# One-hots for four tokens at a time, their weighting on GpSimd, in a hybrid decoder step with a product-key expert layer

## The edit

For each quad VectorE makes two instructions on 128x512 in place of eight on 128x128: both one-hots of four tokens, by comparing `asc_p` repeated four times with the four columns of `picks_t` repeated 128 times. GpSimd then multiplies `one1` in place with the weights and only then reports the quad ready to TensorE (`ones`). GpSimd's products stand in its program before the fetches and the low half of each half step; `quads_upto` says up to which quad, two beyond the last one that TensorE multiplies before that step's second half.

```diff
--- before.py
+++ after.py
@@ -1555,11 +1555,9 @@
 
             for n in range(GBLOCKS * QUADS):
                 dve.wait_ge(ff["gate_mm"], n + 1)
-                for j in range(4):
-                    c = 4 * n + j
-                    ts(one2[n % HOT][:, j, :], asc_p, picks_t[:, 1, c:c + 1], None, ALU.is_equal)
-                    last = ts(one1[n % HOT][:, j, :], asc_p, picks_t[:, 0, c:c + 1], picks_t[:, 2, c:c + 1], ALU.is_equal, ALU.mult)
-                last.then_inc(ff["ones"], 1)
+                tt(out=one1[n % HOT][:], in0=bc(asc_p, 1, 4), in1=bc(picks_t[:, 0, 4 * n:4 * n + 4], 2, PK), op=ALU.is_equal)
+                tt(out=one2[n % HOT][:], in0=bc(asc_p, 1, 4), in1=bc(picks_t[:, 1, 4 * n:4 * n + 4], 2, PK), op=ALU.is_equal)\
+                    .then_inc(sx["equal"], 1)
                 if n % QUADS % 2 and n >= HOT:
                     dots(dve, NT, 1)
             dots(dve, NT + 1, PICKS)
@@ -1572,6 +1570,18 @@
                 pool.wait_ge(w_used, k - 1)
                 nc.gpsimd.tensor_tensor(out=w_lo[:, k % 2], in0=raw(k)[:], in1=w_hi[:, k % 2].bitcast(F32),
                                         op=ALU.subtract).then_inc(w_lo_ready, 1)
+            def quads_upto(step):
+
+                step -= 2 * GATE_X0
+                part = 2 * GATE_X
+                return 0 if step < 0 else min(GBLOCKS * QUADS, QUADS * (step // part) + PRE_AFTER[2 * (step % part) + 1] + 2)
+
+            def weigh_ones(n):
+
+                few_wait(pool, "equal", n + 1)
+                nc.gpsimd.tensor_tensor(out=one1[n % HOT][:], in0=one1[n % HOT][:], in1=bc(picks_t[:, 2, 4 * n:4 * n + 4], 2, PK),
+                                        op=ALU.mult).then_inc(ff["ones"], 1)
+
             pool.sem_inc(ff["gate_mm"], HOT)
             for s in range(2):
                 pool.sem_inc(gate_out[s], 16)
@@ -1579,6 +1589,8 @@
             lo_u(pool, 0, 0)
             for x in range(XS):
                 for s in range(2):
+                    for n in range(quads_upto(2 * x + s - 1), quads_upto(2 * x + s)):
+                        weigh_ones(n)
                     for m in FETCH_X[2 * x + s]:
                         fetch(pool, m)
                     if s == 0 or x + 1 < XS:
@@ -1602,7 +1614,7 @@
         few = {"x_in": (x_in[0], 32), "xg_in": (x_in[1], 32), "idx": (gates_act, 2), "dot": (l2_sq, 2 * BH), "act": (l2_rows, 2 * BH),
                "coef": (rope_var, NT), "sum": (l2_done, 2 * BH + 1), "ychunk": (ext_ready, 3 * BH), "yact": (ext_state, 3 * BH),
                "ydve": (conv_done, 3 * BH), "yturn": (qk_turned, 2 * NT), "yadd": (qkt_ready, 2 * NT),
-               "held": (rope_rs, 1)}
+               "held": (rope_rs, 1), "equal": (dl["vm"], BH)}
         sx = {n: s_ for n, (s_, _) in few.items()}
 
         def few_wait(eng, name, n):
```

## What the kernel has to compute

```python
        i1 = jnp.take_along_axis(top_i[:, :, 0], best_c // PEER_TOPK, axis=-1)
        i2 = jnp.take_along_axis(top_i[:, :, 1], best_c % PEER_TOPK, axis=-1)
        experts = i1 * PEER_KEYS + i2
        gate = jax.nn.softmax(best_s, axis=-1)
        pre = jnp.einsum('td,thkd->thk', xt, expert_u[experts]).astype(jnp.float32)
        act = jax.nn.gelu(pre, approximate=False)
        return jnp.einsum('thk,thkd->td', (gate * act).astype(xt.dtype), expert_v[experts])
```

## Baseline

| what | value |
|---|---|
| time, median of 3 (lowest to highest) | 2309.12 us (2304.73 to 2314.86) |
| profiled execution: its time, its span | 2308.13 us, 2306.3 us |
| busy of the span: TensorE, VectorE, ScalarE, GpSimd | 2050.8, 1583.5, 771.7, 1159.3 us |
| second one-hot line (L1561): first to last start | 1266.8 to 1558.9 us |
| busy in 1350 to 1400 us: TensorE, VectorE, ScalarE, GpSimd | 42.49, 50.00, 18.32, 18.86 us |
| busy in 1600 to 1640 us: TensorE, VectorE, ScalarE, GpSimd | 40.00, 20.22, 12.23, 35.31 us |

### Its profile

The page is one execution under the profiler, slowest core; times in us unless marked ns, Lnnn a source line. Parts: engine busy times, 40 slices in busy tenths (PEclk is TensorE's granted clock), DMA queues, the critical chain, the costliest instruction groups (busy, mean ns, idle before and its releaser), DMA issues.

```text
span 2306.3 us, 34698 instructions
## 1 busy us (share of the span) xinstructions
PE 2050.8 (89%) x12706; PEld 1908.5 (83%) x12706; DVE 1583.5 (69%) x3094; ACT 771.7 (33%) x1228; POOL 1159.3 (50%) x632
## 2 busy tenths in 40 slices
PE   5999878786768897999998888889989999999998
PEld 5989744575748896998888887889979999999998
DVE  2478443344433202779986999994469999999996
ACT  3223133323221323444444334333323333333332
POOL 2336000031113232477676343437788888888884
PEclk9999787988958898999999999999989999999999
DMA  5664354243523254477778567769979998999894
GB/s 183 214 224 158 133 160 160 66 164 156 190 76 122 85 230 166 145 243 225 233 236 272 214 237 263 257 239 367 364 273 315 320 318 309 309 319 313 313 325 139
DMA packets 176598, 520.95 MB, mean 226 GB/s; under 512 B 15153, under 2 KB 86065, under 8 KB 170705
## 3 DMA queue, kind: packets, MB, share of 16 engines
q1 hardware_dynamic: 136560, 290.94, 36.7%
q0 software_dynamic: 36864, 134.23, 17.5%
q10 hardware_dynamic: 3056, 94.24, 10.7%
HBM read 456.81 MB, written 128.49 MB: 254 GB/s over the span
## 4 chain that ended last, share of the span: by engine, by line
DVE 42%; PE 40%; issue 6%; POOL 4%; DMA 4%; ACT 4%; SPq 0%; ACTq 0%; DVEq 0%; PEldq 0%; POOLq 0%
DVE acc_g L1883 10%; DVE act_l L1867 9%; PE bank L2241 6%; PE bank L2242 6%; PE bank L2243 6%; DVE one L1561 6%; DVE one L1560 5%; DVE rows_g L1731 3%; POOL u_lo L1706 3%; PE twin L2241 2%; PE twin L2243 2%; PE twin L2242 2%; PE twin L492 1%; PE bank L511 1%; DMA w_raw<-wpq 1%
## 5 line engine op out<-in xcount | busy, mean ns | idle before, releaser
L1706 POOL TENSOR_TENSOR u_lo<-u_raw,u_hi 128x1024 fp32r<-128x1024 f32 x128 | 316.4, 2472 | 330.4 <-ACT u_hi L1686 329.8
L2241 PE MATMUL bank<-hn_hi,u_hi 128*128 128x416 f32 x1024 | 374.6, 366 | 33.4 <-POOL u_lo L1706 32.5
L1911 POOL TENSOR_TENSOR v_lo<-v_raw,v_hi 128x1024 fp32r<-128x1024 f32 x128 | 336.6, 2631 | 70.4 <-ACT v_hi L1836 69.2
L2242 PE MATMUL bank<-hn_lo,u_hi 128*128 128x416 f32 x1024 | 363.6, 355 | 0.0
L2243 PE MATMUL bank<-hn_hi,u_lo 128*128 128x416 f32 x1024 | 362.1, 354 | 0.0
L1883 DVE SCALAR_TENSOR_TENSOR acc_g<-rows_g,coef,acc_g 128x1024 f32<-128x1024 f32 x127 | 289.9, 2282 | 17.1 <-DMA rows_g<-ev,idx_g 16.6
L2242 PE MATMUL bank<-a_lo,v_hi 128*128 128x416 f32 x768 | 269.1, 350 | 0.0
L2241 PE MATMUL bank<-a_hi,v_hi 128*128 128x416 f32 x768 | 269.1, 350 | 0.0
L2243 PE MATMUL bank<-a_hi,v_lo 128*128 128x416 f32 x768 | 269.0, 350 | 0.0
L2241 PEld LDWEIGHTS bank<-hn_hi,u_hi 128*128 128x128 f32 x1024 | 196.0, 191 | 49.1 <-POOL u_lo L1706 46.3
L1867 DVE TENSOR_TENSOR act_l<-act_l,gin 128x416 f32<-128x416 f32 x128 | 229.2, 1791 | 0.6 <-DMA act_l<-acts_dram 0.5
(11 more groups left out here) (414 smaller groups left out, 4629.3 us busy)
## 6 DMA issues: line engine op xcount, KB each, us to landing
u_raw<-eu SPq DMA_DIRECT2D x128, 512.0 KB, 4.9
v_raw<-ev SPq DMA_DIRECT2D x128, 512.0 KB, 4.7
k_s<-kc ACTq DMA_DIRECT2D x29, 1104.0 KB
v_s<-vc ACTq DMA_DIRECT2D x29, 1104.0 KB
acts_dram<-act_c SPq DMA_DIRECT2D x128, 208.0 KB, 3.9
gates_dram<-gst ACTq DMA_DIRECT2D x8, 3328.0 KB, 12.3
gin<-gates_dram SPq DMA_DIRECT2D x32, 832.0 KB, 8.1
act_l<-acts_dram SPq DMA_DIRECT2D x64, 416.0 KB, 5.6
```

What stands on the lines that cost most here:

```text
L1706: nc.gpsimd.tensor_tensor(out=u_lo[s][:], in0=u_raw[2 * (x % 2) + s][:], in1=u_hi[s][:].bitcast(F32), op=ALU.subtract).then_inc(dn["ulo"], 1)
L1911: nc.gpsimd.tensor_tensor(out=v_lo[f % 4][:], in0=v_raw[f % 4][:], in1=v_hi[f % 4][:].bitcast(F32), op=ALU.subtract).then_inc(dn["vlo"], 1)
L2241: nc.tensor.matmul(out, ah, bh, start=first and i == 0, stop=False)
L2242: nc.tensor.matmul(out, ah, bl, start=False, stop=False)
```

## On the chip

The edit cost 0.57% of the run time.

With the change the kernel takes 2321.57 us (median of 20 runs, 2312.32 to 2328.83); the kernel before took 2309.47 us (20 runs, 2290.03 to 2316.21) beside it. The ratio is 1.0057 with a 95% interval of 1.0041 to 1.0073: slower by 12 us. The profiled execution has a span of 2327.0 us, against 2306.3 us before.

The account below looks back on a forecast made before the run. GpSimd (about 270 us) and TensorE (253 us), in order and coupled, were to bound the gate-table stage at about 272 us instead of 292; the 20 us gained gave a forecast of 2289 us, range 2272 to 2308.

Parts of the forecast that it names:

- VectorE stops being the bound: Gate-table stage: one-hots of 143 us and dot products of 61 us need some 204 us of VectorE, not all 292.
- The step that failed: Gate-table stage: with GpSimd at about 270 us and TensorE at 253, coupled, about 272 us, a gain of 20.
- The rival: Gate stage: GpSimd's low halves 1 us or more late in 32 steps; stage 305, time 2322 us; over 0.5% slower: 0.09.
- Two terms: Gate-table stage: 104 GpSimd products at 1.27 us, 132 us in all; TensorE without its waits, 253 us.
- a gain or loss in the stage reaches the end: After the gate stage: TensorE and GpSimd start what follows after their last gate work, so the 20 us gain carries through.

## Looking back

### Why the prediction was wrong

**The main cause.** The kernel became slower, 2321.57 us against 2309.47, because GpSimd's products, which wait for VectorE's one-hots, were put ahead of its indirect fetches, while VectorE makes the next one-hots only after a dot product on a fetched row. With two rows of lead this closes a ring: fetch, dot product, one-hots, product, fetch. In the stage in which the gate tables are made, 302 us from the first to the last one-hot (292 before), the dot products waited 96.0 us for rows; before they waited for none. Asking for the rows two further ahead, with all else as changed, brought the waits to 5.0 us, the stage to 243 us and the kernel to 2257.17 us, 2.0% faster than the kernel before, which took 2304.36 us beside it and the runs that follow. Moving the fetches in front of the products brought 22.7 us of waits and 2282.77 us. Adding only GpSimd's wait for the one-hots to the kernel before, with no product on it, cost 52 us (2356.61 us), with 45.1 us of waits for rows on VectorE. Keeping the product on VectorE, with nothing on GpSimd that waits for one-hots, gave 2286.83 us.

**That VectorE stops being the bound: right, and well sized.** One one-hot instruction of 128x512 was priced at 0.686 us and took 0.684 and 0.679 us; VectorE's busy time in the stage was estimated at 204 us and was 181 us, since successive one-hots overlap and start 0.60 us apart.

**The step that failed: "I expect the stage to take about 272 us, a gain of 20 us."** The sum added what each engine does and took the highest, some 270 us on GpSimd. The fetches entered with their 43.5 us of issuing and the dot products with 1.27 us each; the way of a row through the DMA, 4.2 to 13.6 us, entered with nothing, because before it was hidden. It was hidden because GpSimd waited for no one-hot in front of its fetches and issued them 11 to 27 us ahead through most of the stage. With the change it showed as the 96.0 us of waits, and the stage grew by 10 us instead of shrinking by 20. The prediction did say that the engines sit "in order and coupled", but it followed that coupling to the low halves and to the one-hot buffers, not to the instruction that stood directly behind the products in the diff.

**The rival: near in time, wrong in mechanism.** It had GpSimd deliver the low halves late, stage 305 us, time 2322 us. The stage came out at 302 us and the time at 2321.57, but TensorE waited for low halves only 2.3 us in the stage. It waited 42.9 us for weighted one-hots. One half of the rival was right: GpSimd was held in order by one-hots not yet made, 73.1 us in the stage; what came late behind them was the rows. That its numbers came out is luck.

**Two terms were oversized.** A product on GpSimd was priced at 1.27 us from another product of the same size and took 1.04 us, so GpSimd was busy 223 us in the stage, where the sum had 263 (10.6 of them idle). TensorE's need was put at 253 us (292 less its waits). Between the first and the last gate matmul, a stretch with the same matmuls in each kernel, it was busy 254.66 us before and, with the rows two further ahead, 242.96 of 249.56 us. With the ring opened that way the change came out 32 us below the forecast of 2289 us.

**That a gain or loss in the stage reaches the end: right.** Against the kernel before, the stage changed by +10, -34, -49, +46 and -18 us (as changed, fetches first, rows further ahead, wait alone, products on VectorE), the time by +12, -22, -47, +52 and -18 us: the sign each time, the size within 12 us.

### What to carry to other kernels

When work is moved to another engine, look at what stands behind it in that engine's order: a transfer issued there inherits every wait in front of it. Follow the chain from the moved wait through the issue, the landing and the consumer; if it comes back to the same wait, the lead in rows must cover the whole turn, landing included, and a latency that the old profile shows as no wait at all is not a latency of zero. Compare how far ahead of its use a transfer is issued, not only how busy its issuer is.

### What the runs showed of the hardware

The indirect fetch of 128 rows of 4 KB landed 4.2 us (least) to 13.6 us (most) after the start of its issue in the stage of the kernel after, with a median of 5.2. The slowest came near the stores of the gate tables: stores were issued at 1448.9, 1489.5 and 1532.0 us, and the rows asked for at 1453.9, 1494.3 and 1530.9 us took 10.3, 9.4 and 13.6 us. All nine fetches of the stage that took over 9 us, and no others, were asked for between 1.0 us before and 6.2 us after a store. That the stores cause it was not tested by itself. The Trainium skill, "DMA: Bandwidth & Descriptors", section "Anatomy of one DMA — SWDGE (gpsimd) path", gives a fit of 2.0 us plus bytes over 436 GB/s, an estimate of 3.2 us for these 512 KB. Counted from the end of GpSimd's issuing instruction (0.97 us long), the shortest fetch of that stage took 3.2 us, which agrees; the median took 4.3 and the longest 12.7 us, which the estimate does not cover.

The product on VectorE with both operands in SBUF took 670 to 2717 ns, mean 1001, in the run that had it there: 670 to 684 ns in the 50 cases with nothing running on GpSimd, 726 to 732 in the 7 beside a fetch's issue alone, and 1386 on average in the 47 that overlapped a low half. The one-hots of the same size with one operand in PSUM took 670 to 692 ns there, beside low halves or not, and never more than 693 in the kernel after, where GpSimd was busy 223 of 303 us. The Trainium skill, "SBUF — State Buffer", section "Who interferes with whom", says that a VectorE instruction with two SBUF inputs contends with a GpSimd instruction that reads SBUF, and one with at most one SBUF input does not outside the two-port modes: these traces agree.

GpSimd's product of 128x512 with a repeated weight column took 1040 ns in the kernel after, where a product of the same size elsewhere in the trace before took 1272 ns. Why it is shorter was not tried.

TensorE's granted clock was 0.93 in the stage after, against 0.99 before. Between 1368 and 1570 us it fell seven times to its lower level, 1.2 GHz, for 34 us in all, each time during or just after an idle stretch of TensorE of 2.4 to 5.8 us; before, it stayed at 2.4 GHz from 1274.3 us to the end of the stage. So the waits came first. What the lower clock added is at most some 6 us, an estimate: on the chain that ended last TensorE's instructions hold 11.7 of those 34 us, and at the upper level they would take no less than half.
